# A decoder layer on eight cores: the feed-forward stage with its elementwise operands in PSUM, three raw down tiles split a round ahead, and wide sums of squares

## The chip, the cores and the metric

The kernel runs on the 8 cores of one Trainium2 chip, one launch, every core with its own 256 of the 2048 tokens. Each core has TensorE (PE, matrix products), VectorE (DVE), ScalarE (ACT), GpSimd (POOL), SyncE (SP, which here only issues transfers) and 16 DMA engines. The metric is the device time of the slowest core in microseconds. The granted clock of TensorE is given as a share of 2.4 GHz: 1.00 is 2.4 GHz, 0.50 is 1.2 GHz.

## What is computed

A decoder layer: normalised input, a combined projection, a gated convolution and a forgetting attention in parallel, one output projection, then the part that matters here:

```python
x = x + mix @ w_o[l]                       # x1
h = rmsnorm(x, g_ffn[l])
u = causal_dwconv(h @ w_up[l], w_ffn_conv[l])   # width 3
a, g = u[..., :D_FF], u[..., D_FF:]
x = x + (jax.nn.silu(g) * a) @ w_down[l]   # x2
return rmsnorm(x, g_final)
```

D_MODEL is 1024, D_FF 2816, everything float32.

## The kernel before, in words

Channels lie on the 128 partitions and tokens along the free dimension: Q = 258 columns with the two halo tokens, OWN = 256 without. C = 8 is the number of channel tiles of 128. Every product is made of three matmuls from operands split into a high and a low float32r part: hi·hi, hi·lo, lo·hi. Splitting is done in two steps, high part by ScalarE (a copy to float32r), low part by a subtraction: of weights on GpSimd (`w_lo`, `Slabs.low`, L201), of everything else on VectorE.

The function `mix_and_feed` is the last of three blocks. Its five engine programs are written by hand, each a list in program order, tied by semaphores that are waited for with constants.

- **Output projection** (o slabs, two groups of four). The second group completes mix @ w_o, channel tile c in bank c of PSUM; VectorE adds `x_own` to it into `x1` in SBUF (L1699), ScalarE writes `h_hi` (L1624), VectorE `h_lo` (L1702), ScalarE the square `sq` (L1629), and VectorE adds the eight squares one by one into `x1_sq` (`add_square`, L1694). TensorE sums over partitions with a matrix of ones (`sum_x1`, L1518), ScalarE takes the root, VectorE the reciprocal (`rstd_h`, L1710).
- **Rounds** f = 0 to 21 (F = 22). A round has two up slabs, n = 2f and 2f+1 (value half and gate half), each of 8 tiles, 24 matmuls, into PSUM bank n % 4; and one down tile of 128 rows, 24 matmuls into the eight half banks 4 to 7. TensorE's order is up(0), up(1), up(2), down(0), up(3), down(1), and so on, then down(20), down(21): down lags by DOWN_LAG = 2.
- **Elementwise work of a round.** VectorE z = psum · rstd_h into `z_sb` (L1718); ScalarE the first tap into `u_sb` (L1640); VectorE four more taps (L1726); ScalarE silu into `s_sb` (L1645); VectorE `ff` = u · silu (L1732); ScalarE `ff_hi` (L1649); VectorE `ff_lo` (L1735); then ScalarE `dn_hi` (L1600) and VectorE `dn_lo` (L1738) of the same round's down tile. ScalarE splits the two up slabs of two rounds later (`w_hi`, L194) between the taps and the silu; GpSimd follows with `w_lo`. Slabs have four places; `dn_raw`, `dn_hi`, `dn_lo` have two.
- **End.** x2 = down + x1 (L1742), squares (L1655), pairs added by GpSimd (L1476), summed by TensorE (L1584) into per-token columns, root, reciprocal, spread over the partitions through a diagonal matrix (L1590), scaled by VectorE (six tiles, L1751) and GpSimd (two, L1480), stored in four transfers issued by SP (L1457).

TensorE frees an up bank as soon as z is out of it: up waits for `z_ready` of the slab four before.

## Time and profile before

| | |
|---|---|
| timed runs | 619.47, 621.29 (median), 624.96 us |
| profiled execution | 618.25 us |
| its span on the slowest core (core 4) | 616.5 us; cores 611.4 to 616.5 |
| mean granted clock, core 4 | 0.976 |
| busy in the span: PE, DVE, ACT, POOL | 577.2, 427.9, 306.2, 281.7 us |
| `mix_and_feed` | from about 372 us; rounds from 397; last down matmul 605 |

Times in rows are microseconds from the start of the span, on core 4 unless said. A row in order of time is: start, length, engine, line, operation, output <- inputs, how many are merged in it, and in brackets how long the engine stood idle before it and whose work ended that. Matmuls overlap: each is shown about 0.28 us long, while the next starts 0.12 us after it.

### The profile page before, as it was taken

How to read it: one execution, taken by the hardware profiler on the slowest of the kernel's cores; microseconds unless marked ns; L12 is line 12 of the kernel's file. 1: busy time of each engine (PE TensorE's matmuls, PEld its weight loads, DVE VectorE, ACT ScalarE, POOL GpSimd, SP SyncE). 2: the span in 40 equal slices, each digit the busy share in tenths (PEclk: the TensorE clock that was granted, in tenths of full speed). 3: DMA queues.
4: the chain of work that ended last, by engine and by line, in shares of the span. 5: the costliest groups of instructions: out<-in, count | busy, mean ns of one | idle time of the engine just before them, and what ended most of it. 6: DMA issues, size and time to landing. Idle time of an engine off the chain costs nothing. (4 is left out here: it accounts for less than half of the span.)

```text
span 616.5 us, 10975 instructions; the slowest of 8 cores (611.4 to 616.5 us)
## 1 busy us (share of the span) xinstructions
PE 577.2 (94%) x4244; PEld 546.2 (89%) x4244; DVE 427.9 (69%) x589; ACT 306.2 (50%) x501; POOL 281.7 (46%) x170
## 2 busy tenths in 40 slices
...
GB/s 235 181 205 174 168 172 69 183 158 69 270 138 177 248 191 220 288 172 210 164 138 233 258 69 142 224 18 107 203 199 158 157 205 193 151 171 205 137 35 69
...
## 3 DMA queue, kind: packets, MB, share of 16 engines
...
q10 hardware_dynamic: 144, 0.00, 0.0%
...
## 5 line engine op out<-in xcount | busy, mean ns | idle before, releaser
L201 POOL TENSOR_TENSOR w_lo<-w_raw,w_hi 128x1024 fp32r<-128x1024 f32 (+1 forms) x72 | 179.3, 2509 | 147.7 <-ACT w_hi L194 137.1
L84 PE MATMUL psum<-h_hi,w_hi 128*128 128x258 f32 x352 | 103.0, 293 | 1.8 <-POOL w_lo L201 1.3
L85 PE MATMUL psum<-h_lo,w_hi 128*128 128x258 f32 x352 | 100.5, 286 | 0.0
L86 PE MATMUL psum<-h_hi,w_lo 128*128 128x258 f32 x352 | 100.0, 284 | 0.0
L194 ACT ACTIVATE w_hi<-w_raw 128x1024 fp32r<-128x1024 f32 (+1 forms) x72 | 72.9, 1048 | 19.1 <-PE psum L86 12.1
L1035 POOL TENSOR_TENSOR p_lo<-p_sb,p_hi 128x516 fp32r<-128x516 f32 x37 | 49.2, 1335 | 57.5 <-ACT p_hi L1176 57.2
L84 PE MATMUL psum<-w_hi,x_hi 128*128 128x260 f32 x256 | 73.1, 286 | 0.0
L86 PE MATMUL psum<-w_hi,x_lo 128*128 128x260 f32 x256 | 72.3, 283 | 0.0
L84 PEld LDWEIGHTS psum<-h_hi,w_hi 128*128 128x128 f32 x352 | 67.3, 191 | 5.4 <-POOL w_lo L201 4.2
L85 PE MATMUL psum<-w_lo,x_hi 128*128 128x260 f32 x256 | 72.1, 281 | 0.0
L86 PEld LDWEIGHTS psum<-h_hi,w_lo 128*128 128x128 f32 x352 | 67.7, 192 | 0.0
L85 PEld LDWEIGHTS psum<-h_lo,w_hi 128*128 128x128 f32 x352 | 67.5, 192 | 0.1
L481 POOL TENSOR_TENSOR k_lo<-k_f,k_hi 128x512 fp32r<-128x512 f32 (+1 forms) x20 | 25.3, 1265 | 86.7 <-ACT k_hi L596 86.7
L1170 ACT ACTIVATE p_sb<-psum 128x516 f32<-128x516 f32 x64 | 38.3, 598 | 35.8 <-PE psum L1088 32.4
L84 PE MATMUL psum<-x_hi,wk_hi 128*128 128x512 f32 x128 | 51.1, 400 | 3.0 <-DVE x_lo L667 3.0
L1562 PE MATMUL psum<-ff_hi,dn_hi 128*128 128x256 f32 x176 | 49.5, 281 | 4.5 <-DVE dn_lo L1738 4.5
L1256 DVE TENSOR_TENSOR run_max<-run_max,psum 128x516 f32<-128x516 f32 x56 | 38.6, 689 | 18.4 <-PE psum L1068 12.0
L86 PE MATMUL psum<-x_hi,wk_lo 128*128 128x512 f32 x128 | 49.9, 390 | 0.0
L85 PE MATMUL psum<-x_lo,wk_hi 128*128 128x512 f32 x128 | 49.9, 390 | 0.0
L1564 PE MATMUL psum<-ff_lo,dn_hi 128*128 128x256 f32 x176 | 49.3, 280 | 0.0
L1566 PE MATMUL psum<-ff_hi,dn_lo 128*128 128x256 f32 x176 | 49.3, 280 | 0.0
L1732 DVE TENSOR_TENSOR ff<-u_sb,s_sb 128x256 f32<-128x256 f32 x22 | 34.3, 1557 | 20.8 <-ACT s_sb L1645 20.8
(194 smaller groups left out, 1627.1 us busy)
## 6 DMA issues: line engine op xcount, KB each, us to landing
...
```

Of the source, the lines that this page charges most:

```text
L84: nc.tensor.matmul(out, l_hi, r_hi, start=start and n == 0, stop=False)
L85: nc.tensor.matmul(out, l_hi, r_lo, start=False, stop=False)
L86: last = nc.tensor.matmul(out, l_lo, r_hi, start=False, stop=stop and n == len(parts) - 1)
L194: self.nc.scalar.activation(hi, raw, ACT.Copy).then_inc(self.hi_ready, 1)
L201: self.nc.gpsimd.tensor_tensor(lo, raw, hi.bitcast(F32), ALU.subtract).then_inc(self.split, 1)
L1035: g.tensor_tensor(p_lo[:, n % SPLIT_RING, :, :], p_sb[:, n % P_RING, :, :], p_hi[:, n % SPLIT_RING, :, :].bitcast(F32), ALU.subtract).then ...
L1170: nc.scalar.activation(p_sb[:, n % P_RING, :, :], score_ps(n), ACT.Exp).then_inc(exp_done, 1)
L1256: v.tensor_tensor(run_max[:, :, :], run_max[:, :, :], first_ps, ALU.max).then_inc(maxed, 1)
L1562: nc.tensor.matmul(to, dn_hi[:, f % 2, cols], ff_hi[:, f % 2, :], start=f == 0 and c % 2 == 0, stop=False, skip_group_check=True)
L1564: nc.tensor.matmul(to, dn_hi[:, f % 2, cols], ff_lo[:, f % 2, :], start=False, stop=False, skip_group_check=True)
L1566: end = nc.tensor.matmul(to, dn_lo[:, f % 2, cols], ff_hi[:, f % 2, :], start=False, stop=last, skip_group_check=True)
L1732: v.tensor_tensor(ff[:, f % 2, :], u_sb[:, 2 * f % 4, :], s_sb[:, f % 2, :], ALU.mult) \
```

## The change

x1 is computed twice, into SBUF as before and in place in its PSUM bank; `h_lo` reads the copy in PSUM. z is computed in place in its PSUM bank, the taps read it there, silu is written into the gate half's bank, and `ff` replaces z in the value half's bank. `z_sb`, `s_sb`, `ff` and `x1_sq` are gone. A bank comes free for the next up slab when `ff_lo` has been made (value half) or `ff` (gate half). The down tile has three places instead of two, and `dn_hi`, `dn_lo` are made a round ahead. ScalarE's `w_hi` of the coming slabs stands at the end of its round. The eight squares of x1 are added by two wide additions, and the sum is made in the middle of up(1) by two matmuls. At the end x2 and its squares are made in pieces of two tiles (the last two single), the last two squares go to TensorE without GpSimd's addition, and ScalarE issues the transfer of GpSimd's piece.

```diff
+    DN_RING = 3
...
+        DOWN_AHEAD = [(), (1, 2)] + [(f + 1,) for f in range(2, F - 1)] + [()]
+        LAST_GROUPS = [(c, 2) for c in range(0, C - 2, 2)] + [(C - 2, 1), (C - 1, 1)]
...
         @block.sync
...
+            for f in range(DN_RING - 1):
+                load_down(f)
             for f in range(F):
-                load_down(f)
                 for half in range(2):
                     slabs.load(sp, KV_SLABS + FIRST_UP + PLACES + 2 * f + half)
+                load_down(f + DN_RING - 1)
...
         @block.gpsimd
...
-                pool.wait_ge(h_split, (2, 4, C, C)[n])
+                if n < 2:
+                    pool.wait_ge(h_split, 2 * n + 2)
+                elif n == PLACES - 1:
+                    pool.wait_ge(x1_added, 2)
...
         @block.tensor
...
-                sum_x1()
...
-                    if n >= UP_BANKS:
-                        pe.wait_ge(z_ready, n - UP_BANKS + 1)
-                    else:
-                        pe.wait_ge(x1_ready, n + 1)
-                    up_tiles(n, range(C)).then_inc(raised, 1)
+                    if n >= UP_BANKS and half == 0:
+                        pe.wait_ge(ff_split, f - UP_BANKS // 2 + 1)
+                    elif n >= UP_BANKS:
+                        pe.wait_ge(ff_ready, f - UP_BANKS // 2 + 1)
+                    up_tiles(n, range(2))
+                    if n == 2:
+                        sum_x1()
+                    up_tiles(n, range(2, C)).then_inc(raised, 1)
...
-            for c in range(0, C, 2):
-                pe.wait_ge(x2_added, c // 2 + 1)
+            for c in (*range(0, C - 2, 2), C - 2, C - 1):
+                if c < C - 2:
+                    pe.wait_ge(x2_added, c // 2 + 1)
+                else:
+                    pe.wait_ge(x2_squared, C // 2 - 1 + c - (C - 3))
...
         @block.scalar
...
-                for half in range(2):
-                    slabs.high(act, KV_SLABS + FIRST_UP + PLACES + 2 * f + half)
+                if f == 0:
+                    slabs.high(act, KV_SLABS + FIRST_UP + PLACES + 2)
                 act.wait_ge(convolved, 4 * f + 4)
...
-                down_high(f)
+                if f == 0:
+                    slabs.high(act, KV_SLABS + FIRST_UP + PLACES + 3)
+                for ahead in DOWN_AHEAD[f]:
+                    down_high(ahead)
+                if f >= 1:
+                    for half in range(2):
+                        slabs.high(act, KV_SLABS + FIRST_UP + PLACES + 2 + 2 * f + half)
...
+            act.wait_ge(out_ready[0], OUT_ON_POOL)
+            act.dma_start(out[:, 0:OUT_ON_POOL, :], out_sb[:, 0:OUT_ON_POOL, :]).then_inc(out_stored, DMA)
...
         @block.vector
...
                     v.tensor_tensor(x1[:, c, :], psum[:, c, 0:Q], x_own[:, c, :], ALU.add).then_inc(x1_ready, 1)
+                    v.tensor_tensor(psum[:, c, 0:Q], psum[:, c, 0:Q], x_own[:, c, :], ALU.add).then_inc(x1_kept, 1)
...
+            dve.wait_ge(x1_squared, C)
+            for n in (C // 2, C // 4):
+                v.tensor_tensor(sq[:, 0:n, :], sq[:, 0:n, :], sq[:, n:2 * n, :], ALU.add).then_inc(x1_added, 1)
...
-                    v.tensor_tensor(z_sb[:, n % 4, :], psum[:, n % UP_BANKS, 0:Q], rstd_h[:, :],
-                                    ALU.mult).then_inc(z_ready, 1)
+                    z = psum[:, n % UP_BANKS, 0:Q]
+                    v.tensor_tensor(z, z, rstd_h[:, :], ALU.mult).then_inc(z_ready, 1)
...
+                ff = psum[:, 2 * f % UP_BANKS, 0:OWN]
+                v.tensor_tensor(ff, u_sb[:, 2 * f % 4, :], psum[:, (2 * f + 1) % UP_BANKS, 0:OWN], ALU.mult) \
```

VectorE between the last tile of the output projection and the first z, before (x is `x1`, x_sq is `x1_sq`):

```order
L1699 TENSOR_TENSOR x<-psum,x_own 128x258 [waits mixed]
L1699 TENSOR_TENSOR x<-psum,x_own 128x258
L1702 SCALAR_TENSOR_TENSOR h_lo<-x,g_ffn,h_hi 128x258 [waits h_hi_ready] x2
L1694 TENSOR_TENSOR x_sq<-x_sq,sq 128x258 [waits x1_added,x1_squared] x4
L1710 RECIPROCAL rstd_h<-rms_h 128x258 [waits rms_h_ready]
L1718 TENSOR_TENSOR z_sb<-psum,rstd_h 128x258 [waits raised,rstd_h_ready]
L1718 TENSOR_TENSOR z_sb<-psum,rstd_h 128x258 [waits raised]
```

and after, where a `psum` among the inputs is the bank of x1 or of z:

```order
L1726 TENSOR_TENSOR x<-psum,x_own 128x258 [waits mixed]
L1727 TENSOR_TENSOR psum<-psum,x_own 128x258
L1726 TENSOR_TENSOR x<-psum,x_own 128x258
L1727 TENSOR_TENSOR psum<-psum,x_own 128x258
L1731 SCALAR_TENSOR_TENSOR h_lo<-psum,g_ffn,h_hi 128x258 [waits x1_kept,h_hi_ready] x2
L1735 TENSOR_TENSOR sq<-sq 128x1032 [waits x1_squared]
L1735 TENSOR_TENSOR sq<-sq 128x516 [waits x1_added]
L1702 TENSOR_TENSOR dn_lo<-dn_raw,dn_hi 128x1024 [waits dn_hi_ready]
L1740 RECIPROCAL rstd_h<-rms_h 128x258 [waits rms_h_ready]
L1747 TENSOR_TENSOR psum<-psum,rstd_h 128x258 [waits raised,rstd_h_ready]
L1747 TENSOR_TENSOR psum<-psum,rstd_h 128x258 [waits raised]
```

The single additions of squares (L1694) are gone, two wide ones stand in their place, each x has a twin in PSUM, and the first `dn_lo` now stands ahead of the reciprocal.

ScalarE from the root of the squares' sum to the silu of round 1, before:

```order
L1632 ACTIVATE rms_h<-psum,eps 128x258 [waits x1_summed]
L1640 ACTIVATE u_sb<-z_sb,w_ffn_conv 128x256 [waits z_ready] x2
L194 ACTIVATE w_hi<-w_raw 128x1024 [waits raised,w_loaded0]
L194 ACTIVATE w_hi<-w_raw 128x1024 [waits raised,w_loaded1]
L1645 ACT_TABLE_LOAD
L1645 ACTIVATE s_sb<-u_sb 128x256 [waits convolved]
L1649 ACTIVATE ff_hi<-ff 128x256 [waits ff_ready]
L1600 ACTIVATE dn_hi<-dn_raw 128x1024 [waits dn_loaded0]
L1640 ACTIVATE u_sb<-z_sb,w_ffn_conv 128x256 [waits z_ready] x2
L194 ACTIVATE w_hi<-w_raw 128x1024 [waits raised,w_loaded2]
L194 ACTIVATE w_hi<-w_raw 128x1024 [waits raised,w_loaded3]
L1645 ACTIVATE s_sb<-u_sb 128x256 [waits convolved]
```

and after:

```order
L1615 ACTIVATE dn_hi<-dn_raw 128x1024 [waits dn_loaded0]
L1649 ACTIVATE rms_h<-psum,eps 128x258 [waits x1_summed]
L194 ACTIVATE w_hi<-w_raw 128x1024 [waits raised,w_loaded0]
L194 ACTIVATE w_hi<-w_raw 128x1024 [waits raised,w_loaded1]
L1659 ACTIVATE u_sb<-psum,w_ffn_conv 128x256 [waits z_ready] x2
L194 ACTIVATE w_hi<-w_raw 128x1024 [waits raised,w_loaded2]
L1664 ACT_TABLE_LOAD
L1664 ACTIVATE psum<-u_sb 128x256 [waits convolved]
L1669 ACTIVATE ff_hi<-psum 128x256 [waits ff_ready]
L194 ACTIVATE w_hi<-w_raw 128x1024 [waits raised,w_loaded3]
L1659 ACTIVATE u_sb<-psum,w_ffn_conv 128x256 [waits z_ready] x2
L1664 ACTIVATE psum<-u_sb 128x256 [waits convolved]
```

One down tile and two up slabs now stand around the root, one up slab between the taps and the first silu, one behind `ff_hi`; the down tiles of rounds 1 and 2 come in round 1.

TensorE, the rows with a wait, from the end of up(0) on, before (L84 is the first matmul of a slab, L1562 of a down tile):

```order
L84 MATMUL psum<-h_hi,w_hi 128x258 [waits h_split]
L1518 MATMUL psum<-x_sq,ones 128x258 [waits x1_added]
L84 MATMUL psum<-h_hi,w_hi 128x258 [waits x1_ready,w_split]
L84 MATMUL psum<-h_hi,w_hi 128x258 [waits x1_ready,w_split]
L84 MATMUL psum<-h_hi,w_hi 128x258 [waits z_ready,w_split]
L84 MATMUL psum<-h_hi,w_hi 128x258 [waits z_ready,w_split]
L1562 MATMUL psum<-ff_hi,dn_hi 128x256 [waits rms_h_ready,ff_split,dn_split]
```

and after (L1574 is the first matmul of a down tile):

```order
L84 MATMUL psum<-h_hi,w_hi 128x258 [waits h_split]
L84 MATMUL psum<-h_hi,w_hi 128x258 [waits w_split]
L1526 MATMUL psum<-sq,ones 128x258 [waits x1_added]
L84 MATMUL psum<-h_hi,w_hi 128x258 [waits w_split]
L84 MATMUL psum<-h_hi,w_hi 128x258 [waits ff_split,w_split]
L84 MATMUL psum<-h_hi,w_hi 128x258 [waits ff_ready,w_split]
L1574 MATMUL psum<-ff_hi,dn_hi 128x256 [waits rms_h_ready,ff_split,dn_split]
```

The first matmul of up(2), the first that waits for `z_ready` before, waits for `ff_split` now, and the sum stands inside up(1).

## Rows read from the trace of the kernel before

**Rows 1.** Windows: us, busy (count) of PE, PEld, DVE, ACT, POOL, PEclk, DMA, GB/s

```profile
120.00:130.00 10.00, 10.00 (x63) 8.99 (x62) 6.15 (x7) 3.65 (x6) 3.88 (x3) 1.00 0.37 140
412.00:413.00 1.00, 1.00 (x8) 1.00 (x8) 0.76 (x3) 1.00 (x3) 0.00 (x0) 0.66 0.00 0
480.90:489.70 8.80, 8.80 (x74) 8.65 (x73) 7.14 (x10) 4.46 (x8) 5.07 (x3) 1.00 0.50 179
```

**Rows 2.** Order of time, TensorE, up slabs of rounds 4 and 10

```profile
435.37 0.39 PE L84 MATMUL psum<-h_hi,w_hi 128*128 128x258 f32 x1
...
488.09 0.28 PE L1566 MATMUL psum<-ff_hi,dn_lo 128*128 128x256 f32 x1
488.32 0.39 PE L84 MATMUL psum<-h_hi,w_hi 128*128 128x258 f32 x1
```

**Rows 3.** Chain of waits, one round: start us, us, what

```profile
491.01 1.21 DVE dn_lo L1738
493.42 1.47 ACT w_hi L194 x2
495.74 1.63 DVE ff L1732
```

**Rows 4.** Order of time, GpSimd and VectorE, the same round

```profile
485.72 5.09 POOL L201 TENSOR_TENSOR w_lo<-w_raw,w_hi 128x1024 fp32r<-128x1024 f32 x2 [3.73 <-ACT w_hi L194]
...
489.03 2.06 DVE L1735 TENSOR_TENSOR ff_lo<-ff,ff_hi 128x256 fp32r<-128x256 f32 x1 [0.48 <-ACT ff_hi L1649]
```

**Rows 5.** Order of time, start of the stage, four engines

```profile
385.16 7.31 POOL L201 TENSOR_TENSOR w_lo<-w_raw,w_hi 128x1024 fp32r<-128x1024 f32 x3 [2.96 <-ACT w_hi L194]
...
388.44 0.76 DVE L1699 TENSOR_TENSOR x<-psum,x_own 128x258 f32<-128x258 f32 x2 [3.41 <-PE psum L86]
389.53 3.22 DVE L1702 SCALAR_TENSOR_TENSOR h_lo<-x,g_ffn,h_hi 128x258 fp32r<-128x258 f32 x2 [0.33 <-ACT h_hi L1624]
...
398.90 0.39 PE L84 MATMUL psum<-h_hi,w_hi 128*128 128x258 f32 x1 [0.44 <-DVE h_lo L1702]
...
407.85 1.23 PE L1518 MATMUL psum<-x_sq,ones 128*128 128x258 f32 x2 [4.34 <-DVE x_sq L1694]
408.51 0.78 PE L84 MATMUL psum<-h_hi,w_hi 128*128 128x258 f32 x1
...
409.62 1.77 DVE L1710 RECIPROCAL rstd_h<-rms_h 128x258 f32<-128x258 f32 x1 [1.83 <-ACT rms_h L1632]
...
414.71 1.28 ACT L1645 ACT_TABLE_LOAD   x1
...
416.42 0.39 PE L84 MATMUL psum<-h_hi,w_hi 128*128 128x258 f32 x1
...
426.54 0.39 PE L84 MATMUL psum<-h_hi,w_hi 128*128 128x258 f32 x1 [1.28 <-POOL w_lo L201]
```

**Rows 6.** Windows of core 3, columns as in rows 1

```profile
604.00:605.00 1.00, 1.00 (x6) 1.00 (x6) 0.75 (x2) 0.47 (x2) 0.64 (x1) 0.50 0.00 0
606.00:607.00 1.00, 1.00 (x9) 0.94 (x9) 0.28 (x1) 0.74 (x2) 0.36 (x2) 0.99 0.00 0
```

**Rows 7.** Order of time, end of the stage, five engines

```profile
595.70 0.75 DVE L1718 TENSOR_TENSOR z_sb<-psum,rstd_h 128x258 f32<-128x258 f32 x2
595.84 0.39 PE L1562 MATMUL psum<-ff_hi,dn_hi 128*128 128x256 f32 x1 [1.44 <-DVE dn_lo L1738]
...
598.41 0.42 ACT L1645 ACTIVATE s_sb<-u_sb 128x256 f32<-128x256 f32 x1 [1.34 <-DVE u_sb L1726]
...
599.76 0.43 DVE L1735 TENSOR_TENSOR ff_lo<-ff,ff_hi 128x256 fp32r<-128x256 f32 x1 [0.48 <-ACT ff_hi L1649]
...
602.03 0.39 PE L1562 MATMUL psum<-ff_hi,dn_hi 128*128 128x256 f32 x1 [3.08 <-DVE dn_lo L1738]
...
604.34 2.75 POOL L1476 TENSOR_TENSOR sq<-sq 128x256 f32<-128x256 f32 x4 [16.28 <-ACT sq L1655]
...
611.31 2.58 SPq L1457 DMA_DIRECT2D out<-out_sb  x4
```

More of the change, by code:

```diff
@@ L1338, in mix_and_feed @@
 def mix_and_feed(nc, k, a, out, psum, slabs):
+    DN_RING = 3
     with ExitStack() as ctx:
         m = Memory(nc, ctx)
-        dn_raw = m.sb("dn_raw", [P, 2, D])
-        dn_hi = m.sb("dn_hi", [P, 2, D], F32R)
-        dn_lo = m.sb("dn_lo", [P, 2, D], F32R)
+        dn_raw = m.sb("dn_raw", [P, DN_RING, D])
+        dn_hi = m.sb("dn_hi", [P, DN_RING, D], F32R)
+        dn_lo = m.sb("dn_lo", [P, DN_RING, D], F32R)
         x_own = m.sb("x_own", [P, C, Q])
@@ L1472, in _ @@
                     slabs.low(pool, KV_SLABS + FIRST_UP + PLACES + 2 * f + half)
-            for c in range(0, C, 2):
-                pool.wait_ge(x2_squared, c + 2)
+            for c in range(0, C - 2, 2):
+                pool.wait_ge(x2_squared, c // 2 + 1)
                 g.tensor_tensor(sq[:, c, 0:OWN], sq[:, c, 0:OWN], sq[:, c + 1, 0:OWN], ALU.add).then_inc(x2_added, 1)
@@ L1516, in sum_x1 @@
             def sum_x1():
-                pe.wait_ge(x1_added, C - 1)
-                nc.tensor.matmul(h_sum_ps, ones[:, :], x1_sq[:, :], start=True, stop=True).then_inc(x1_summed, 1)
+                pe.wait_ge(x1_added, 2)
+                nc.tensor.matmul(h_sum_ps, ones[:, :], sq[:, 0, :], start=True, stop=False)
+                nc.tensor.matmul(h_sum_ps, ones[:, :], sq[:, 1, :], start=False, stop=True).then_inc(x1_summed, 1)
             def up_tiles(n, cs):
@@ L1560, in down @@
                     to, last = down_ps(c), f == F - 1
-                    nc.tensor.matmul(to, dn_hi[:, f % 2, cols], ff_hi[:, f % 2, :], start=f == 0 and c % 2 == 0,
+                    nc.tensor.matmul(to, dn_hi[:, dn, cols], ff_hi[:, f % 2, :], start=f == 0 and c % 2 == 0,
                                      stop=False, skip_group_check=True)
-                    nc.tensor.matmul(to, dn_hi[:, f % 2, cols], ff_lo[:, f % 2, :], start=False, stop=False,
+                    nc.tensor.matmul(to, dn_hi[:, dn, cols], ff_lo[:, f % 2, :], start=False, stop=False,
                                      skip_group_check=True)
-                    end = nc.tensor.matmul(to, dn_lo[:, f % 2, cols], ff_hi[:, f % 2, :], start=False, stop=last,
+                    end = nc.tensor.matmul(to, dn_lo[:, dn, cols], ff_hi[:, f % 2, :], start=False, stop=last,
                                            skip_group_check=True)
@@ L1633, in _ @@
                                  scale=1.0 / D).then_inc(rms_h_ready, 1)
+            for n in range(PLACES, PLACES + 2):
+                slabs.high(act, KV_SLABS + FIRST_UP + n)
             for f in range(F):
@@ L1669, in _, with down_low @@
             v = nc.vector
+            def down_low(f):
+                dve.wait_ge(dn_hi_ready, f + 1)
+                v.tensor_tensor(dn_lo[:, f % DN_RING, :], dn_raw[:, f % DN_RING, :],
+                                dn_hi[:, f % DN_RING, :].bitcast(F32), ALU.subtract).then_inc(dn_split, 1)
             dve.wait_ge(sums_placed, 2)
```

94 lines of the change are left out of this document (43 added, 51 removed).

## Prediction

> **What bounds the kernel now.** I read the profile in this order: windows and order of time for the rounds, the chain of waits, the start and the end of the stage, then the clock. Only the stage that the change touches can move, from 385 us on.
>
> A middle round looks saturated: TensorE is busy 8.80 of 8.80 us at full clock. It is not quite. The last down matmul starts at 488.09 and the first up matmul at 488.32, where neighbours stand 0.12 apart, after waiting for GpSimd's `w_lo`; it then lasts 0.39 instead of 0.28 us, which puts the next one 0.10 late [rows 1, 2]. (A matmul is shown 0.28 long but gives way after 0.12, so an idle time shown on TensorE costs 0.16 more than it says, and 0.10 of slow start.) The first up matmul of round 4 starts at 435.37, that of round 10 at 488.32: six periods of 8.83 us. Without 0.11 of gap and 0.10 of slow start a period is **8.62 us**: 72 matmuls at 0.12, up 5.8 and down 2.8.
>
> The chain of waits tells who makes TensorE late: it runs through `ff`, `dn_lo`, then ScalarE's two `w_hi`, then `ff` again, never through TensorE [rows 3]. Two links are far too long. `ff` takes 1.63 us on VectorE, `ff_lo` 2.06, and the same `ff_lo` without GpSimd beside it takes 0.43 [rows 3, 4, 7]. GpSimd runs two `w_lo` from 485.72 to 490.81, and `ff_lo`, started at 489.03, ends 0.28 us after them. So two vector operations a round stand still until a `w_lo` is over. That comes to (1.63−0.43)+(2.06−0.43) = 2.8 us of an 8.83 us loop. The loop VectorE-ScalarE is the clock of the stage, but TensorE's own 8.62 lies only 0.21 below it.
>
> At the start three waits stand on TensorE: 0.44 us for `h_lo`, 4.34 us for the sum of squares, after which the clock is at its lower level (1.2 GHz) until 412.7 (0.66 over the microsecond from 412), and 1.28 us for `w_lo` [rows 1, 5]. At the end there are two waits for `dn_lo`, 1.44 and 3.08 us [rows 7].
>
> **The change part by part.**
>
> *Operands in PSUM.* Is an operation with one SBUF and one PSUM input held by GpSimd? While one run of three `w_lo` went from 385.16 to 392.47, two `x` (PSUM and SBUF) took 0.76 us together, and two `h_lo` (both SBUF) 3.22 [rows 5]. So `h_lo`, the four taps, `ff` and `ff_lo` go free, at about 0.43 us each. The Trainium skill (VectorE: DVE Perf Modes, The TRN2 errata) has a PSUM source 62 cycles dearer for VectorE than an SBUF one, about 0.065 us by its clock; by it six operations after z would cost 0.4 us more on the way to `ff_lo`, which lengthens the one wait below by as much and makes the sum 12.9 instead of 13.3. The rows hold against it: 0.38 for each `x` from PSUM, 0.43 for `ff_lo` from SBUF. I take no surcharge.
>
> *Middle rounds.* ScalarE's two `w_hi` now come last, and wait for the up tiles of the next round. Call T the end of up(f). The last round, which has no `w_hi` and no GpSimd beside it, shows the free chain: z starts at 595.70, silu at 598.41, `ff_lo` ends at 600.19: 2.7 and 1.8 us [rows 7]. In a middle round the first tap waits until ScalarE ends its second `w_hi` at T+1.1 (about 1.0 each) instead of 0.45 behind z, so silu starts at T+3.4 and `ff_split` comes at T+5.2. `dn_hi` of the next round follows, then `dn_lo` (1.21) [rows 3] until T+7.0. Below 8.62: TensorE becomes the bound. A slab's `w_lo` (about 2.5) is ready by T+3.7, over 7 us before up(f+2) asks for it, so the 0.21 goes away in 18 rounds (up(4) to up(21)): **−3.8 us**, at least −1.9 if only the slow start stays.
>
> *The new wait.* Up tiles now need the bank's `ff` split: up(f+2) waits for `ff_split` of f. TensorE reaches up(f+2) at T+11.4 (down, up, down: 2.8+5.8+2.8), 6.2 us later than T+5.2: free in the rounds. In round 2 it is not, because no down work stands before it. `dn_raw` has three places, each loaded over a round before `dn_hi` wants it, and SP's loads of `w_raw` are issued about two rounds ahead even behind its waits for `dn_split`: nothing.
>
> *Start.* `h_lo` is not held any more; each pair costs VectorE two more additions (0.76) and still keeps up (a pair of tiles comes every 2.9 us, its four additions and two `h_lo` take 2.5): c=5 is done at 396.7, needed at 398.7. That takes 0.7 us off (0.44+0.16+0.10). up_first ends at 402.65. Squares: one addition of 1032 columns, priced by `dn_lo` (1024 columns, 1.21), and one of 516 (0.7). The third `w_lo` (397.3 to 399.7) may hold the first, so both are done at 401.8; TensorE, which first does two tiles of up(1), asks at 403.4. The 4.34 us vanish. Then the two sum matmuls: the one sum of before held TensorE for 0.66 us at the low clock (407.85 to 408.51) [rows 5]; two at the high clock are as long, and with a slow matmul behind them I take 0.87. up(1) ends at 402.65 + 5.8 + 0.87 = 409.3.
>
> On the other side: root at 404.5, reciprocal after `dn_lo(0)` 405.0 to 406.8 (1.77), z at 406.8, which by the free chain gives a silu at 409.5; but ScalarE, done with its taps at 408.2, now has a `w_hi` (1.0) and the table load (1.28 us) [rows 5] ahead of it, so silu starts at 410.5 and `ff_lo` ends at **412.3**. up(2) stands from 409.3 to 412.35: a **new wait of 3.05 us**. Before, up(1) began at 408.51 and ran at half rate until 412.7, so up(2) began only at 416.42 [rows 5]: it now begins **4.0 us** earlier.
>
> Does the clock fall in this wait? Idle 3.08 us before 602.03 left core 4 at its high level (the matmul behind it is 0.39 long, that at 408.51 0.78) [rows 5, 7]. Core 3, as long idle in the same place two microseconds earlier, shows 0.50 at 604 and 0.99 at 606 [rows 6]. Eight cores run and the slowest counts, so I take a drop. Before, up(1) took 7.9 us (408.51 to 416.42) instead of 5.8, 2.1 lost in one low stretch [rows 5]. I take **+2.0**; bounds are 0 (no drop) and 2.6 (core 3's 6.0 us low, at 0.44 lost per microsecond when a matmul takes 0.215 instead of 0.12). Then the 1.28 us before up(3) goes (1.5 with its restart), since its slabs are split by 415.7 and TensorE gets there at 423. Start: −4.0+2.0−1.5 = **−3.5 us**, between −5.5 and −2.9.
>
> *End.* `dn_lo` is a round ahead; down(21) is reached 5.6 us after T, `ff_lo` is done at T+4.5 by the free chain: both waits go, 1.59+0.10 and 3.24+0.11, **−5.0 us**. The last squares skip GpSimd's addition (2.75 us for four, 0.69 each), −0.7; wide adds and squares save nothing, as the last two are narrow. Four output transfers are issued by SP one after another over 2.58 us [rows 7], the last behind GpSimd's; now ScalarE sends GpSimd's piece. Bounds 0 and one issue of 0.4: −0.3. Together **−6.0 us** [rows 7].
>
> **Sum.** −3.8−3.5−6.0 = −13.3 on the profiled execution of 618.25 us: 604.95. That execution lies 3.0 below the median of the three timed runs, 621.29; so the median after is 621.29−13.3 = **608.0 us**, 2.1% faster.
>
> **Rivals.**
> 1. *The start gives back all it gained.* `dn_lo(0)` and GpSimd's fourth `w_lo` are released together; where `w_lo` wins, the reciprocal and all behind it come late (+0.8 with ScalarE's queue), the clock falls for 6.0 us: start −2.1; and in the rounds the slow start stays, −1.9. Sum −10.0: **611.3**. For: nothing orders the two. Against: VectorE needs no semaphore of another engine to begin, GpSimd does. 0.17.
> 2. *Clock stays up, nothing lost.* Start −5.5, sum −15.3: **606.0**. For: core 4 after 3.08 us idle [rows 7]. Against: eight cores would all have to keep it. 0.10.
> 3. *PSUM operands are held as SBUF ones.* `ff` and `ff_lo` keep 1.63 and 2.06. In the new order they lie after `w_lo` anyway, but the last `h_lo` (3.22 a pair) and first z come late: end −6.0, rounds −2, start 0, sum −8: **613.3**. Against: the `x` rows. 0.03.
> 4. *Slower: banks come free too late.* With ff in the bank, a round is (chain + 5.8)/2 if the chain from the end of up(f) to `ff_split` is above 11.4 us; at 11.9 the gain in the rounds is gone, at 13.4 a round is 9.6, +0.77 in 18 rounds, +14, less the 6 of the end and 0 from the start: +8, **629**. The chain, by rows 5.2 us, would have to more than double, each PSUM operation taking over 1.5 us. 0.02.
> 5. *Slower: the clock is cut because TensorE gets denser.* The PEclk is 1.00 in a middle round with 8.80 of 8.80 busy and from 120 to 130 with 10.00 of 10.00 [rows 1]. A cut to the lower level for one of the 18 rounds would cost 8.6×0.79 = 6.8 us; two such rounds eat the gain: **621**, three **628**. The Trainium skill (TensorE: Matmul & The Clock Gate, Seeing it yourself) says that a peak-current limit takes a die to 1.95 GHz once three cores run dense matmuls; by it the rounds would be a fifth longer. This case's trace disagrees, with 1.00 in both rows. 0.02.
>
> **The numbers.** Forecast 0.66, rivals 0.17, 0.10, 0.03, 0.02, 0.02. Timing noise between runs is 619.47 to 624.96, so the range goes from 603.5 to 613. About 1% is what a measurement of this kernel tells from no change, that is 615.1 and 627.5. Faster: forecast, 1, 2 and 3 = 0.93 with a little of each lost to noise; same 0.05; slower 0.02.
>
> **What would show it.** No vector `ff` or `ff_lo` above 0.5 us; first up matmuls 8.62 apart with no wait on `w_lo`; TensorE idle about 3 us before up(2), waiting for `ff_lo`, and no idle before the sum; at the end three blocks of down matmuls without a gap; `x2` sum released by ScalarE. Wrong if rounds stay at 8.8, if up(2) waits over 4 us, or if gaps before `down` remain.

## The result and the profile after

| | before | after |
|---|---|---|
| median, range | 621.39 us, 619.47 to 624.96 | 605.42 us, 604.63 to 607.0 |
| median of all runs | 621.39 (4 runs) | 606.21 (4 runs) |
| ratio, 95% interval | | 0.9751 [0.9717, 0.9785] |
| profiled execution; span of slowest core | 618.25; 616.5 (core 4) | 604.63; 602.8 (core 1) |
| busy PE, DVE, ACT, POOL | 577.2, 427.9, 306.2, 281.7 | 572.7, 363.2, 307.6, 275.0 |

The changed kernel is 2.5% faster, 15.5 us by the ratio, where 13.3 were forecast. One of its four runs, in which the cores of one die show a lower granted clock and take longer, is left out of the ratio and of the first row.

The chain that ended last, page of the kernel after. Before, this line read DVE 16%, ACT 9%, issue 8%, PE 5%.

```profile
PE 36%; ACT 1%; DVE 1%; issue 1%; POOL 0%; POOLq 0%
PE psum L84 8%; PE psum L85 8%; PE psum L86 8%; PE psum L1576 3%; PE psum L1578 3%; PE psum L1574 3%; PE psum L1599 0%; DVE rstd_h L1740 0%; ACT L1664 0%; ACT w_hi L194 0%; ACT u_sb L1659 0%; ACT x L1689 0%; POOLq L1342 0%; DVE out_sb L1771 0%; POOL sq L1484 0%
```

The chain now follows TensorE's own matmuls; `ff`, `ff_lo` and `dn_lo` have left it. A middle round, in order of time, TensorE, VectorE, ScalarE and GpSimd of core 1 (one fence, the engines one after another):

```profile
481.04 0.29 PE L1578 MATMUL psum<-ff_hi,dn_lo 128*128 128x256 f32 x1
481.16 0.29 PE L84 MATMUL psum<-h_hi,w_hi 128*128 128x258 f32 x1
...
489.81 0.29 PE L84 MATMUL psum<-h_hi,w_hi 128*128 128x258 f32 x1
...
488.65 1.66 DVE L1754 SCALAR_TENSOR_TENSOR u_sb<-psum,w_ffn_conv,u_sb 128x256 f32<-128x256 f32 x4 [1.08 <-ACT u_sb L1659]
490.76 0.43 DVE L1759 TENSOR_TENSOR psum<-u_sb,psum 128x256 f32<-128x256 f32 x1 [0.46 <-ACT psum L1664]
491.64 0.42 DVE L1764 TENSOR_TENSOR ff_lo<-psum,ff_hi 128x256 fp32r<-128x256 f32 x1 [0.45 <-ACT ff_hi L1669]
492.59 1.23 DVE L1702 TENSOR_TENSOR dn_lo<-dn_raw,dn_hi 128x1024 fp32r<-128x1024 f32 x1 [0.52 <-ACT dn_hi L1615]
...
488.16 0.82 ACT L1659 ACTIVATE u_sb<-psum,w_ffn_conv 128x256 f32<-128x256 f32 x2
490.34 0.39 ACT L1664 ACTIVATE psum<-u_sb 128x256 f32<-128x256 f32 x1 [1.36 <-DVE u_sb L1754]
...
488.33 2.42 POOL L201 TENSOR_TENSOR w_lo<-w_raw,w_hi 128x1024 fp32r<-128x1024 f32 x1 [0.49 <-ACT w_hi L194]
```

Two first up matmuls stand 8.65 us apart, 0.12 behind the last down matmul and without the 0.39 us of a restart [rows 2]. `ff` takes 0.43 and `ff_lo` 0.42 us, where 1.63 and 2.06 stood [rows 3, 4]. In this order neither lies beside a `w_lo` any more: GpSimd's (488.33 to 490.75) ends as `ff` starts. What it lies beside are the four taps, now with one input in PSUM, and they take 1.66 us; with hardly any `w_lo` beside them and both inputs in SBUF they took 1.68 before. Whether `ff` and `ff_lo` in PSUM are free beside a `w_lo` too is read from e2_psum_on_before below. Up(f) ends at T = 487.1: silu starts at T+3.2, `ff_split` comes at T+5.0 and `dn_lo` ends at T+6.7. The forecast said 3.4, 5.2 and 7.0.

The start, the same view, core 1:

```profile
395.49 0.87 DVE L1731 SCALAR_TENSOR_TENSOR h_lo<-psum,g_ffn,h_hi 128x258 fp32r<-128x258 f32 x2
396.44 1.96 DVE L1735 TENSOR_TENSOR sq<-sq 128x1032 f32<-128x1032 f32 x2
398.34 1.23 DVE L1702 TENSOR_TENSOR dn_lo<-dn_raw,dn_hi 128x1024 fp32r<-128x1024 f32 x1
...
398.48 3.32 POOL L201 TENSOR_TENSOR w_lo<-w_raw,w_hi 128x1024 fp32r<-128x1024 f32 x1 [1.95 <-DVE sq L1735]
...
400.42 0.60 PE L1526 MATMUL psum<-sq,ones 128*128 128x258 f32 x2
...
402.00 1.77 DVE L1740 RECIPROCAL rstd_h<-rms_h 128x258 f32<-128x258 f32 x1 [2.44 <-ACT rms_h L1649]
...
407.37 0.39 ACT L1664 ACTIVATE psum<-u_sb 128x256 f32<-128x256 f32 x1
...
406.20 0.28 PE L86 MATMUL psum<-h_hi,w_lo 128*128 128x258 f32 x1
409.25 0.55 PE L84 MATMUL psum<-h_hi,w_hi 128*128 128x258 f32 x1 [2.76 <-DVE ff_lo L1764]
```

Two `h_lo` take 0.87 us, not 3.22 [rows 5], and nothing stands before the sum of squares, which waited for 4.34 us before. Before, the last additions of squares lay beside two `w_lo` (core 4 of the kernel before, VectorE and GpSimd):

```profile
401.83 5.97 DVE L1694 TENSOR_TENSOR x_sq<-x_sq,sq 128x258 f32<-128x258 f32 x4
...
401.99 4.99 POOL L201 TENSOR_TENSOR w_lo<-w_raw,w_hi 128x1024 fp32r<-128x1024 f32 x2 [3.44 <-DVE h_lo L1702]
```

These four took 5.97 us. After, the two wide ones take 1.96, and two things changed with them: there are fewer operations, and GpSimd's next `w_lo` waits until both are made (`x1_added`, 2), so none lies beside them. No run separates the two. The first `dn_lo` starts 0.14 us ahead of that `w_lo`, on all eight cores: `dn_lo` keeps its 1.23 us, and `w_lo` takes 3.32 instead of 2.42. So the hold works in both directions.

The new wait at up(2) is there, released by `ff_lo`: 3.05 us from start to start, 2.93 more than the usual 0.12. Behind it the clock fell on some cores. Windows of the two microseconds from 411, columns as in rows 1, cores 1 and 3 of the same execution:

```profile
core 1: us, PE busy (x) PEld busy (x) DVE busy (x) ACT busy (x) POOL busy (x), PEclk, DMA share, GB/s
411.00:413.00 2.00, 2.00 (x11) 2.00 (x11) 1.09 (x4) 0.82 (x3) 1.40 (x1) 0.50 0.01 4
...
core 3: us, PE busy (x) PEld busy (x) DVE busy (x) ACT busy (x) POOL busy (x), PEclk, DMA share, GB/s
411.00:413.00 2.00, 2.00 (x19) 2.00 (x18) 1.03 (x3) 1.29 (x3) 0.96 (x1) 1.00 0.02 4
```

In the same time core 1 has 11 matmuls at the lower level (1.2 GHz) and core 3 has 19 at the higher (2.4 GHz), after equal waits. The clock fell on six cores and stayed up on cores 3 and 5.

The end, in order of time on core 4, whose clock stayed up in the waits before and until behind the sum after:

```profile
588.79 2.69 ACT L1682 ACTIVATE sq<-out_sb 128x512 f32<-128x512 f32 x5 [2.14 <-DVE out_sb L1771]
589.50 2.08 POOL L1484 TENSOR_TENSOR sq<-sq 128x256 f32<-128x256 f32 x3 [21.58 <-ACT sq L1682]
590.20 2.94 PE L1599 MATMUL psum<-ones,sq 128*128 128x2 f32 x20
593.47 0.17 DVE L1773 RECIPROCAL rstd_o_col<-rms_o 128x2 f32<-128x2 f32 x1 [2.48 <-ACT rms_o L1685]
```

In the kernel before, the clock of core 4 fell inside the same sum. Its last four small matmuls, columns as in rows 1:

```profile
607.30:608.40 1.10, 0.78 (x4) 0.69 (x4) 0.00 (x0) 0.28 (x2) 0.00 (x0) 0.50 0.00 0
```

After, the last down matmul starts at 589.91, with no gap over 0.5 us since up(21) on any core. GpSimd makes three additions instead of four [rows 7], but TensorE now needs 20 small matmuls instead of 16.

To compare executions whose first half, which the change leaves alone, differs by microseconds, I cut the stage at the starts of the same instructions on every core: the first x addition, the first up matmul of rounds 0, 3, 4 and 21, the last down matmul, and the end of the span. Mean of eight cores, with the lowest and highest, in us:

| piece | before | after | gain |
|---|---|---|---|
| first x to up(0) | 8.4 | 8.4 | 0 |
| up(0) to up(3) | 29.68 (29.64 to 29.71) | 25.29 (24.01 to 26.69) | 4.4 |
| up(3) to up(21), 18 periods | 159.0 | 155.64 | 3.4 |
| up(21) to last down matmul | 20.41 (19.29 to 21.57) | 14.28 (all) | 6.1 |
| last down matmul to end | 11.68 (11.20 to 12.41) | 11.39 (10.96 to 12.26) | 0.3 |
| whole stage | 229.2 | 215.0 | 14.2 |

So 14.2 of the 15.5 us lie in the stage, as a mean of cores, while the 15.5 go by the slowest core. The rest is no more than the part ahead differs by itself, where the first x addition starts between 380 and 392 us depending on core and execution.

### The profile page after: what moved, and what is told of

The parts are those of the page before. It is cut to its first block and busy times, and to the rows that moved or that the text cites. A ratio compares the mean times of both kernels' runs of the same rounds, so it can differ in the third digit from the quotient of the medians.

```text
span 602.8 us, 10941 instructions; the slowest of 8 cores (596.3 to 602.8 us)
## 1 busy us (share of the span) xinstructions
PE 572.7 (95%) x4250; PEld 545.5 (90%) x4250; DVE 363.2 (60%) x589; ACT 307.6 (51%) x498; POOL 275.0 (46%) x169
## 5 line engine op out<-in xcount | busy, mean ns | idle before, releaser
L201 POOL TENSOR_TENSOR w_lo<-w_raw,w_hi 128x1024 fp32r<-128x1024 f32 (+1 forms) x72 | 173.9, 2428 | 138.3 <-ACT w_hi L194 130.3
L194 ACT ACTIVATE w_hi<-w_raw 128x1024 fp32r<-128x1024 f32 (+1 forms) x72 | 75.4, 1058 | 59.3 <-PE psum L86 52.3
L84 PE MATMUL psum<-h_hi,w_hi 128*128 128x258 f32 x352 | 101.4, 288 | 2.8 <-DVE ff_lo L1764 2.8
L84 PE MATMUL psum<-w_hi,x_hi 128*128 128x260 f32 x256 | 73.1, 285 | 0.0
L84 PEld LDWEIGHTS psum<-h_hi,w_hi 128*128 128x128 f32 x352 | 67.9, 193 | 3.0 <-issue 2.9
L84 PE MATMUL psum<-x_hi,wk_hi 128*128 128x512 f32 x128 | 51.6, 403 | 3.2 <-DVE x_lo L667 3.2
L1574 PE MATMUL psum<-ff_hi,dn_hi 128*128 128x256 f32 x176 | 49.3, 280 | 0.0
L1754 DVE SCALAR_TENSOR_TENSOR u_sb<-psum,w_ffn_conv,u_sb 128x256 f32<-128x256 f32 x88 | 36.8, 477 | 20.3 <-ACT u_sb L1659 20.2
L84 PEld LDWEIGHTS psum<-w_hi,x_hi 128*128 128x128 f32 x256 | 48.2, 188 | 0.6 <-issue 0.2
```

The lines of the kernel that those rows point to most:

```text
L84: nc.tensor.matmul(out, l_hi, r_hi, start=start and n == 0, stop=False)
L194: self.nc.scalar.activation(hi, raw, ACT.Copy).then_inc(self.hi_ready, 1)
L201: self.nc.gpsimd.tensor_tensor(lo, raw, hi.bitcast(F32), ALU.subtract).then_inc(self.split, 1)
L1574: nc.tensor.matmul(to, dn_hi[:, dn, cols], ff_hi[:, f % 2, :], start=f == 0 and c % 2 == 0, stop=False, skip_group_check=True)
L1754: v.scalar_tensor_tensor(u_sb[:, n % 4, :], psum[:, n % UP_BANKS, HALO - back:HALO - back + OWN], w_conv[:, 2 - back, F * half + f:F * hal ...
```

## The experiments

Ratios are against the kernel before on the same chip. The theory, A: the rounds gain because operands in PSUM aren't held by GpSimd, and the start because the sum of squares comes early. The rivals: the new order of ScalarE's and VectorE's work makes the gain; or the third down tile and the split a round ahead do.

**The new order without PSUM operands.** In e1_sbuf_rounds, z, silu and `ff` are in SBUF again, everything else is as after.

```diff
+        z_sb = m.sb("z_sb", [P, 4, Q])
+        s_sb = m.sb("s_sb", [P, 2, OWN])
+        ff_sb = m.sb("ff", [P, 2, OWN])
...
-                    if n >= UP_BANKS and half == 0:
-                        pe.wait_ge(ff_split, f - UP_BANKS // 2 + 1)
-                    elif n >= UP_BANKS:
-                        pe.wait_ge(ff_ready, f - UP_BANKS // 2 + 1)
+                    if n >= UP_BANKS:
+                        pe.wait_ge(z_ready, n - UP_BANKS + 1)
...
-                    v.tensor_tensor(z, z, rstd_h[:, :], ALU.mult).then_inc(z_ready, 1)
+                    v.tensor_tensor(z_sb[:, n % 4, :], z, rstd_h[:, :], ALU.mult).then_inc(z_ready, 1)
```

> The changed kernel with z, silu and ff back in SBUF tiles, order of every engine and the three down tiles kept; a bank comes free at z again. Theory A (the operands in PSUM carry the rounds): the four taps now lie beside w_lo, both inputs in SBUF, and are held until it ends, so the ScalarE-VectorE loop is the clock again: rounds of 8.8 to 9.5 us instead of 8.65, while the 2.8 us wait before up(2) is gone. About 608 to 615 us. Theory B (the new order and the down tiles split ahead did it, PSUM is beside the point): rounds stay 8.65, the wait before up(2) is gone, about 602 us.

Measured: 623.96 us, ratio 1.0038 [1.0012, 1.0064]. The whole gain is gone. The start is short (up(0) to up(3) 22.06 us, since a bank comes free at z and up(2) doesn't wait; a wait of 0.80 us stands before down(0)), but 17 periods from up(4) take 160.27 us, 9.43 each. Order of time on core 3, VectorE, GpSimd, TensorE:

```profile
502.07 0.75 DVE L1750 TENSOR_TENSOR z_sb<-psum,rstd_h 128x258 f32<-128x258 f32 x2
503.22 4.82 DVE L1757 SCALAR_TENSOR_TENSOR u_sb<-z_sb,w_ffn_conv,u_sb 128x256 f32<-128x256 f32 x4 [0.40 <-ACT u_sb L1660]
508.52 0.42 DVE L1764 TENSOR_TENSOR ff<-u_sb,s_sb 128x256 f32<-128x256 f32 x1 [0.48 <-ACT s_sb L1665]
509.43 0.43 DVE L1769 TENSOR_TENSOR ff_lo<-ff,ff_hi 128x256 fp32r<-128x256 f32 x1 [0.48 <-ACT ff_hi L1670]
...
501.92 5.05 POOL L201 TENSOR_TENSOR w_lo<-w_raw,w_hi 128x1024 fp32r<-128x1024 f32 x2 [4.41 <-ACT w_hi L194]
...
504.45 0.39 PE L84 MATMUL psum<-h_hi,w_hi 128*128 128x258 f32 x1 [0.55 <-POOL w_lo L201]
601.11 0.36 PE L1575 MATMUL psum<-ff_hi,dn_hi 128*128 128x256 f32 x1 [2.84 <-DVE ff_lo L1769]
```

`ff` and `ff_lo` are free in this order even from SBUF. It is the four taps that now lie beside GpSimd's two `w_lo`: 4.82 us instead of 1.66. The hold has moved to them and costs 3.2 us, and TensorE waits again. `z_sb`, with one operand in PSUM, takes 0.75 for two beside the first of these `w_lo`. The Trainium skill (SBUF — State Buffer, Who interferes with whom) says that a VectorE instruction with two SBUF inputs contends with a GpSimd instruction that reads SBUF, and one with at most one SBUF input doesn't. The trace agrees: 0.75 for the z pair, 4.82 for the taps.

I had expected 608 to 615 us; it is 9 us more. The period lies within the expected 8.8 to 9.5, but I had left out the end: up(21) to the last down matmul takes 21.04 us on average, with two waits of TensorE for `ff_lo` (the last row shows the first on core 3). The down tiles are split a round ahead here as well, so that alone takes nothing off the 20.41 us of before.

**PSUM operands without the new order.** e2_psum_on_before is the kernel before with z, silu and `ff` in their banks; order, down tiles, x1 and sums stay.

```diff
+                    if n >= UP_BANKS and half == 0:
+                        pe.wait_ge(ff_split, f - UP_BANKS // 2 + 1)
+                    elif n >= UP_BANKS:
+                        pe.wait_ge(ff_ready, f - UP_BANKS // 2 + 1)
...
+                    z = psum[:, n % UP_BANKS, 0:Q]
+                    v.tensor_tensor(z, z, rstd_h[:, :], ALU.mult).then_inc(z_ready, 1)
```

> The kernel before with z, taps, silu and ff in PSUM and nothing else: order of before, two down tiles, narrow squares. Theory A: rounds fall from 8.83 to 8.65 us (-3.2 in 18), the 1.3 us wait for w_lo at up(3) goes (-1.5), up(2) waits some 2 us for ff_lo (+2), the first end wait goes and the second falls to about 1.3 us (-3.7): about 615 us. Theory B (order alone): rounds stay at 8.8, about 621 us.

Measured: 611.40 us, ratio 0.9828 [0.9798, 0.9858]: 10.7 of the 15.5 us. 17 periods from up(4) take 146.54 us, 8.62 each. VectorE, GpSimd and two waits of TensorE, order of time, core 5:

```profile
489.70 0.43 DVE L1728 TENSOR_TENSOR psum<-u_sb,psum 128x256 f32<-128x256 f32 x1 [0.88 <-ACT psum L1644]
490.58 0.42 DVE L1733 TENSOR_TENSOR ff_lo<-psum,ff_hi 128x256 fp32r<-128x256 f32 x1 [0.45 <-ACT ff_hi L1648]
491.53 2.84 DVE L1736 TENSOR_TENSOR dn_lo<-dn_raw,dn_hi 128x1024 fp32r<-128x1024 f32 x1 [0.53 <-ACT dn_hi L1599]
...
488.52 4.76 POOL L201 TENSOR_TENSOR w_lo<-w_raw,w_hi 128x1024 fp32r<-128x1024 f32 x2 [3.32 <-ACT w_hi L194]
...
409.80 1.23 PE L1515 MATMUL psum<-x_sq,ones 128*128 128x258 f32 x2 [4.35 <-DVE x_sq L1693]
...
595.47 0.39 PE L1561 MATMUL psum<-ff_hi,dn_hi 128*128 128x256 f32 x1 [0.24 <-DVE dn_lo L1736]
```

This is the row that the kernel after lacks: `ff` and `ff_lo` lie beside `w_lo` (488.52 to 493.28), as in the kernel before, and take 0.43 and 0.42 us with one operand in PSUM. The operation still with two SBUF inputs, `dn_lo`, is held (2.84 against 1.23 us) and costs TensorE nothing in the rounds. At the end it costs a single wait of 0.24: up(21) to the last down matmul is 14.69 us on average against 14.28. So the three down tiles, split a round ahead, with the order that goes with them are worth 0.4 us, not the 1.3 that I expected. PSUM operands alone take away nearly all of the two waits at the end: 5.7 of 6.1 us. What e2 doesn't have is the early sum: the 4.35 us stand, and up(0) to up(3) takes 30.1 us on average, with a new wait for `ff_lo` in place of that for `w_lo`.

Both experiments and both kernels, period of a round in us (the new order comes with the three down tiles):

| | order of before | new order |
|---|---|---|
| operands in SBUF | 8.83 | 9.43 |
| operands in PSUM | 8.62 | 8.65 |

The rival "order" falls: alone it costs 0.6 us a round. PSUM operands alone bring the whole gain of the rounds.

**h_lo from SBUF.** e6_h_lo_sbuf is the kernel after without the second copy of x1, and `h_lo` reads x1 from SBUF. It ran once.

```diff
-                    v.tensor_tensor(psum[:, c, 0:Q], psum[:, c, 0:Q], x_own[:, c, :], ALU.add).then_inc(x1_kept, 1)
...
-                    dve.wait_ge(x1_kept, c + 1)
-                    v.scalar_tensor_tensor(h_lo[:, c, :], psum[:, c, 0:Q], g_ffn
+                    v.scalar_tensor_tensor(h_lo[:, c, :], x1[:, c, :], g_ffn
```

> The changed kernel with the second x1 in PSUM taken out and h_lo reading x1 from SBUF. If two SBUF inputs are held by w_lo here too: h_lo of the first pair takes about 3 us, of the next over 2, TensorE waits in up(0) again (0.4 us or more), and the wide additions come about 2 us later, so that a short wait (up to 1 us) stands before the sum; up(0) to up(3) about 1 us longer. If the wide additions and the later sum alone took the 4.3 us away: h_lo as short as now or no wait on TensorE, up(0) to up(3) unchanged.

Measured: one run, 612.19 us. Order of time on core 3, VectorE, GpSimd and TensorE:

```profile
399.54 4.38 DVE L1729 SCALAR_TENSOR_TENSOR h_lo<-x,g_ffn,h_hi 128x258 fp32r<-128x258 f32 x2 [0.25 <-ACT h_hi L1640]
404.83 0.89 DVE L1729 SCALAR_TENSOR_TENSOR h_lo<-x,g_ffn,h_hi 128x258 fp32r<-128x258 f32 x2 [0.25 <-ACT h_hi L1640]
...
398.70 4.92 POOL L201 TENSOR_TENSOR w_lo<-w_raw,w_hi 128x1024 fp32r<-128x1024 f32 x2 [0.77 <-DVE h_lo L1729]
...
401.47 0.39 PE L84 MATMUL psum<-h_hi,w_hi 128*128 128x258 f32 x1 [0.32 <-DVE h_lo L1729]
403.97 0.39 PE L84 MATMUL psum<-h_hi,w_hi 128*128 128x258 f32 x1 [1.87 <-DVE h_lo L1729]
```

Two `h_lo` take 4.38 us beside `w_lo` and 0.89 without. Up(0) to up(3) is 26.7 us where the clock held, against 24.0 after: 2.7 us, where I had expected about 1, with two waits of 0.32 and 1.87 and their restarts. Elsewhere it reaches 29.7. No wait stands before the sum. The copy of x1 in PSUM costs VectorE eight more additions and is worth 2.7 us at the least. Each of the two `h_lo` lies beside a `w_lo` of its own and ends 0.3 us after it (401.42 and 403.91, where the `w_lo` end at 401.13 and 403.63).

**The sum right behind up_first.** e3_sum_early is the kernel after with the sum of squares ahead of up(1), not inside it.

```diff
                         if part[0] > 0:
                             end.then_inc(raised, 1)
+                sum_x1()
...
-                    up_tiles(n, range(2))
-                    if n == 2:
-                        sum_x1()
-                    up_tiles(n, range(2, C)).then_inc(raised, 1)
+                    up_tiles(n, range(C)).then_inc(raised, 1)
```

> The changed kernel with the sum of squares asked for right behind up(0), as before, instead of after two tiles of up(1); wide additions kept. My account: the additions are done 0.7 us before TensorE gets there, so no wait appears, all behind it comes 0.7 us earlier and the wait before up(2) falls from 2.8 to about 2.1 us; up(1) itself ends when it did: 605.5 us, less if the clock then stays high. Rival (the move into up(1) is what hides the sum): a wait before the sum of over 1 us, 607 us or more.

Measured: 607.80 us, ratio 0.9763 [0.9737, 0.9789], not told apart from the kernel after, and 2.3 us above what I expected; by the time alone it would be the rival's case. The trace decides against the rival. In the trace there is no wait ahead of the sum, up(0) to up(3) is 23.3 us where the clock held and 24.8 where it fell (after 24.0 and 25.5), and the wait before up(2) is 2.02 us instead of 2.76. The place inside up(1) thus costs 0.7 us and protects from nothing. In the profiled execution (607.77 us) the stage is 1.1 us shorter than after, as a mean of cores; the slowest core enters it at 392.2 us, over 6 us later than after's, in the part that the edit doesn't touch.

**Round 0's ff in a spare bank.** In e4_spare_bank bank 7, not used by down tiles yet, takes `ff` of round 0, so up(2) needs only the taps of round 0, not its `ff_lo`.

```diff
+        def ff_ps(f):
+            return psum[:, 7 if f == 0 else 2 * f % UP_BANKS, 0:OWN]
...
+                    if n == UP_BANKS:
+                        pe.wait_ge(convolved, 3)
-                    if n >= UP_BANKS and half == 0:
+                    elif n >= UP_BANKS and half == 0:
```

> The changed kernel with ff of round 0 alone written to PSUM bank 7, idle until down(0), so that up(2) waits for the taps of round 0 instead of its ff_lo. My account: the 2.8 us wait before up(2) and the low clock behind it go: -2.9 and 0 to -2.7, about 601.5 us (600.5 to 603), time from up(0) to up(3) 21 us on every core instead of 24.0 to 26.7. Rival: w_lo or ff_ready takes the wait's place at up(2) or up(3), and less than 1.5 us is gained: above 604.5 us.

Measured: 604.54 us, ratio 0.9704 [0.9673, 0.9736]: by the ratio 2.9 us less than after, where I had expected about 4. The median lies on the rival's bound of 604.5, but the wait that the rival asks for isn't there in the trace of the next kernel, which has the same edit and is read for both.

**The best version.** e8_best has both edits, and at the end TensorE takes the two single squares (c = 6, 7) before the third pair that GpSimd adds (c = 4).

```diff
-            for c in (*range(0, C - 2, 2), C - 2, C - 1):
+            for c in (*range(0, C - 4, 2), C - 2, C - 1, C - 4):
```

> Three edits on the changed kernel: ff of round 0 in PSUM bank 7, the sum of squares right behind up(0), and at the end TensorE takes the squares of tiles 6 and 7 before the pair 4 and 5, which GpSimd adds late. My account: no wait before up(2), so up(0) to up(3) takes 21.1 us on every core, 2.9 to 5.6 less than changed; the early sum adds nothing to that once no wait is left; the end is 0.4 us shorter where the clock is the same. About 0.970 of before, 601 to 604 us. Rival: a wait for w_lo at up(2) or up(3), over 23 us from up(0) to up(3).

Measured: 603.25 us, ratio 0.9710 [0.9658, 0.9762]; the kernel after, run once more on the same chip, gave 606.78. Up(0) to up(3) is 21.07 us on all eight cores, with no gap and no fall of the clock, against 24.0 to 26.7 after. The whole stage takes 210.4 us (mean of cores), 4.6 less than after. In medians the advantage is 3.5 us, and the intervals overlap; the trace tells them apart better than the time does. The end, from the last down matmul, is 10.99 us on average, 0.4 less than after, as expected.

**The end as before.** e9_spare_old_end has the two edits at the start, and single tiles, four additions on GpSimd and four transfers by SP as in the kernel before.

```diff
-        LAST_GROUPS = [(c, 2) for c in range(0, C - 2, 2)] + [(C - 2, 1), (C - 1, 1)]
+        LAST_GROUPS = [(c, 1) for c in range(C)]
...
-            for c in range(0, C - 2, 2):
+            for c in range(0, C, 2):
...
-            act.wait_ge(out_ready[0], OUT_ON_POOL)
-            act.dma_start(out[:, 0:OUT_ON_POOL, :], out_sb[:, 0:OUT_ON_POOL, :]).then_inc(out_stored, DMA)
```

> The changed kernel with ff of round 0 in bank 7 and the sum early, and with the whole end as it was before the change: additions, squares and GpSimd's sums one or two tiles at a time as before, four transfers from SP. Account from the traces: the end of the change gained nothing in the sum of x2 (TensorE has eight matmuls behind GpSimd's last addition instead of four), so the time from the last down matmul to the end is the same within 0.4 us at the same clock. Prediction's account: 1.0 us longer than with the new end.

Measured: 604.66 us, ratio 0.974 [0.9695, 0.9786]. Last down matmul to end is 11.38 us on average, the kernel after's 11.39 and e8's 10.99; the prediction's account, 1.0 us longer, fails. Core 4 of e9_spare_old_end, order of time, GpSimd, TensorE and VectorE:

```profile
583.00 2.80 POOL L1488 TENSOR_TENSOR sq<-sq 128x256 f32<-128x256 f32 x4 [21.44 <-ACT sq L1683]
583.69 2.77 PE L1600 MATMUL psum<-ones,sq 128*128 128x2 f32 x16
586.79 0.17 DVE L1772 RECIPROCAL rstd_o_col<-rms_o 128x2 f32<-128x2 f32 x1 [2.16 <-ACT rms_o L1686]
```

The same of e8_best:

```profile
582.21 2.07 POOL L1487 TENSOR_TENSOR sq<-sq 128x256 f32<-128x256 f32 x3 [21.59 <-ACT sq L1685]
582.90 2.67 PE L1602 MATMUL psum<-ones,sq 128*128 128x2 f32 x20
585.90 0.17 DVE L1776 RECIPROCAL rstd_o_col<-rms_o 128x2 f32<-128x2 f32 x1 [2.21 <-ACT rms_o L1688]
```

From the start of the last down matmul (583.55 and 582.61) to the reciprocal it is 3.24 us with the old end and 3.29 with e8's. In the kernel after it is 3.56. The clock is at 1.00 in all three. So one addition less on GpSimd gains nothing here; in the kernel after's order it loses 0.3 us.

Behind the reciprocal e8 and e9 differ in the transfers alone. Core 1 of e8_best and then core 0 of e9_spare_old_end, both at 0.50 while rstd is spread:

```profile
588.38 0.17 DVE L1776 RECIPROCAL rstd_o_col<-rms_o 128x2 f32<-128x2 f32 x1 [2.21 <-ACT rms_o L1688]
593.04 0.35 ACTq L1697 DMA_DIRECT2D out<-out_sb  x1
...
586.52 0.17 DVE L1772 RECIPROCAL rstd_o_col<-rms_o 128x2 f32<-128x2 f32 x1 [2.16 <-ACT rms_o L1686]
589.42 2.56 SPq L1466 DMA_DIRECT2D out<-out_sb  x4
```

The last transfer is issued 5.01 us after the start of the reciprocal with ScalarE's help and 5.46 without: 0.45 us. From there to the end it takes another 2.5 to 3.4 us in these two kernels, depending on the core, which is more scatter than the gain.

**The changed kernel again.** e0_changed_again, without an edit, is the control on the chip of e8 and e9.

> The changed kernel once more, on the chip of its neighbours in this list, as the measure for them: 0.975 of before, up(0) to up(3) 24.0 to 26.7 us by core.

Measured: 606.78 us, ratio 0.9761 [0.9722, 0.9800]. The clock fell behind the wait at up(2) on three cores here, on six in the first execution. What it costs changes from one execution to the next.

## Why the prediction was right, and where it was off

The direction, the main mechanism and the range held: 605.4 us lies within 603.5 to 613.0, 2.6 us below the forecast of 608.0. Four terms were mis-sized, and in two of them, both at the end, the cause was wrong as well.

- **Operands in PSUM.** "Four taps, ff and ff_lo go free, about 0.43 each; no surcharge": 1.66 us for the four taps beside a `w_lo` (after), 0.43 and 0.42 for `ff` and `ff_lo` beside one (e2). The experiments without them (9.43 us a round; 4.38 for two `h_lo`) show that this carries the change. The price of a PSUM source that the forecast weighed isn't in these rows: four taps took 1.68 us from SBUF. One of its arguments was weaker than it looks: 0.38 is half of a merged pair of `x`; one `x` alone is 0.42 to 0.43 long, as long as `ff_lo` from SBUF.
- **Rounds, forecast −3.8, measured −3.4.** TensorE became the bound and there is no wait for `w_lo`, as said. The period is 8.646, not 8.62. With PSUM operands in the old order it is 8.620. On core 1 the 24 down matmuls of a round take 2.876 us against 2.844, with no wait among them; the up matmuls hardly differ. Why is open.
- **Start, forecast −3.5, measured −4.4 (mean), −3.0 on the slowest core.** By its steps on core 1, taking off the 2.9 us by which its stage began earlier: reciprocal forecast at 402.1, silu at 407.6, end of `ff_lo` at 409.4, wait 3.05; measured 402.00, 407.37, 409.10, 2.93. The loss by the clock was forecast at 2.0 between 0 and 2.6. It is 0 on two cores, 1.5 on five (25.52 − 24.02) and 2.7 on core 1. The rule "the slowest counts" was right for this execution. Rival 2, that the clock stays up everywhere, did not come, but some cores had it, so it isn't one case or the other but a lottery by core. Rival 1 needed `w_lo` to win over the first `dn_lo`; `dn_lo` started 0.14 us ahead on all eight cores, and the reciprocal came on time. The forecast gives the vanished 4.34 us to the wide additions; that GpSimd now also waits for them it doesn't mention, and no run tells the two apart.
- **Two waits at the end, forecast −5.0, measured −6.1 (mean).** On cores 0, 4 and 5 it is −5.0. I priced them on core 4, whose clock had held. On the other five cores the clock fell in these waits and cost 1.3 to 2.3 us more; rows 6 showed it for core 3. I used that row for the start and not for the end. This is the largest term that I missed. The forecast also gives the gain to `dn_lo` a round ahead. Alone that brings nothing (e1, 21.04 us), while PSUM operands alone bring 5.7 us (e2).
- **Rest of the end, forecast −1.0, measured −0.3.** Even the 0.3 isn't clear: the old end takes 11.68 us before, 11.38 in e9 and 11.01 in e2. The step that failed is "the last squares skip GpSimd's addition, −0.7". GpSimd's last addition does end 0.57 us earlier after the last down matmul (1.67 against 2.24 us on core 4), but TensorE's queue then holds 12 small matmuls instead of 4 and ends 1.56 us behind it instead of 0.99. To the reciprocal it is 3.56 us both before and after, but before, the clock of core 4 had fallen inside this sum (0.50 over 607.3 to 608.4, shown above); with the clock up the old order takes 3.24 (e9). The new order thus costs 0.3 us where I had forecast −0.7. The wait moved from GpSimd to TensorE, and it was the order of the sum that I didn't count. The forecast's sign for it, "x2 sum released by ScalarE", fails with it: ScalarE's squares (591.48) and GpSimd's additions (591.58) end together. The transfer by ScalarE, forecast −0.3, is worth 0.45 us up to the last issue (e8 and e9 at the same clock); the clock when rstd is spread changes the same piece by as much (1.27 and 1.78 us for the same eight matmuls on core 4 of e8 and e9).
- **"dn_raw's three places: nothing."** Right for the rounds, and small at the end: at most 0.4 us by e2.
- **Rivals 3, 4 and 5** did not come. No PSUM operand was held; a bank is split 5.0 us behind T, 6.4 ahead of its need; PEclk in the window 475.0 to 483.6 is 1.00 with TensorE busy throughout.

Taken together, 14.2 us of stage against 13.3: more at the waits of the end and the start (2.0), less in the rounds (0.4) and the rest of the end (0.7). The misses cancel in part. The profiled execution came to 604.63 where 604.95 was forecast, and that is luck: from its slowest core before (core 4) to its slowest after (core 1) the stage itself got 10.8 us shorter (228.1 to 217.3), and another 2.9 come from the part ahead, which the change leaves alone.
